# Evacuation order, value products, and the path of the conv rows in the attention stage of an eight-core decoder trunk

## The edit

Four things. TensorE's value products of the chunk before stand at the end of a step, behind the turns of this step's chunk and all list parts. VectorE empties the banks of the parts that ended a step earlier, and copies a finished output out of bank 5 (now a step later), before it takes the step's maximum, not after it; the wait for a decode part names that part's own last product. The following steps of the output (square, variance, power, transpose) stand one or two steps later in the lists. The conv's rows go once per channel block from SBUF to a scratch in device memory (two DMAs), and each half's stack is read from it by four DMAs, where it was 16 from SBUF to SBUF.

```diff
+    scr_g = nc.dram_tensor("scr_g", [8, 2, 32, 4, 2, 286], BF16).ap()
...
-    LAST = NP + 14
+    LAST = NP + 18
...
-            if s - 4 in BATCH:
-                turns.append(("turn", BATCH[s - 4]))
+            if s - 6 in BATCH:
+                turns.append(("turn", BATCH[s - 6]))
...
     def sp_stack(oc, half):
-        sp.wait_ge(*vd.at("glu", oc, 2, 1))
+        if half == 0:
+            sp.wait_ge(*vd.at("glu", oc, 2, 1))
+            for i in range(2):
+                sp.dma_start(out=scr_g[oc, i].rearrange("c p i t -> p c (i t)"), in_=gT[:, oc, 2 * i:2 * i + 2].rearrange("q i t -> q (i t)")).then_inc(
+                    *g_row.mark(oc))
+            sp.wait_ge(*g_row.at(oc))
         if oc + half > 0:
             sp.wait_ge(*mm.at("conv", oc - 1 + half, 1 - half))
         for j in range(4):
             n = 284 if j < 3 else 283
-            for p in range(4):
-                sp.dma_start(out=stk[32 * j:32 * j + 32, p, :, 0:n],
-                             in_=gT[32 * p:32 * p + 32, oc, 2 * half:2 * half + 2, j:j + n]).then_inc(*stk_in.mark(oc, half, j, p))
+            sp.dma_start(out=stk[32 * j:32 * j + 32, :, :, 0:n],
+                         in_=scr_g[oc, half, :, :, :, j:j + n]).then_inc(
+                *stk_in.mark(oc, half, j))
...
     def pool_att():
-            b = BATCH.get(s - 2)
+            b = BATCH.get(s - 3)
...
     def pe_att():
             for part in mine[0:half]:
                 pe_part(*part)
             k = CHUNK_AT.get(s)
+            if k is not None:
+                pe_turn(k)
+            for part in mine[half:]:
+                pe_part(*part)
             if k is not None and k >= 1:
                 pe_values(k - 1)
             elif s == STEP_OF[NC - 1] + 1:
                 pe_values(NC - 1)
-            if k is not None:
-                pe_turn(k)
-            for part in mine[half:]:
-                pe_part(*part)
...
     def act_att():
-            u = UNIT_AT.get(s - 1)
+            u = UNIT_AT.get(s - 2)
...
     def dve_extra(i):
-            dve.wait_ge(*(mm.at("dvself") if i[1] == 31 else mm.at("dv", 2 * i[1] + 1)))
+            dve.wait_ge(*(mm.at("dvself") if i[1] == 31 else mm.at("dv", 4 * i[1] + 3)))
...
     def dve_att():
         for s in range(LAST):
-            if s < NP:
-                dve_peak(s)
-            u = UNIT_AT.get(s)
+            for i in EXTRA[s - 1] if s > 0 else ():
+                dve_extra(i)
+            u = UNIT_AT.get(s - 1)
             if u is not None:
                 dve.wait_ge(*mm.at("PV", LAST_CHUNK[ENDS[u]]))
                 if u >= 4:
                     dve.wait_ge(*po.at("onb", u // 2 - 2))
                 dve.tensor_copy(out=osb[u // 2 % 2][:, u % 2], in_=ps[:, 5, 0:128]).then_inc(*vd.mark("o", u))
+            if s < NP:
+                dve_peak(s)
             u = UNIT_END.get(s - 1)
             if u is not None:
                 dve_unit(u)
                 if u + 2 < 64:
                     dve_query(u + 2)
-            for i in EXTRA[s - 1] if s > 0 else ():
-                dve_extra(i)
-            b = BATCH.get(s - 2)
+            b = BATCH.get(s - 3)
```

More of the change, by code:

```diff
@@ L278, in emit @@
     stk_in = sig("stk_in", 16)
+    g_row = sig("g_row", 16)
     vs_in = sig("vs_in", 16)
```

## What the kernel has to compute

```python
# u = rms_norm(h); q, k, v, gate_a, cu, gate_c = split(u @ w_in)
def diff_attend(q, k, v, q_pos, k_pos, lam):
    s = jnp.einsum("bqhmd,bkhmd->bhmqk", q, k).astype(jnp.float32) * (HEAD_DIM ** -0.5)
    s = jnp.where(k_pos[None, :] <= q_pos[:, None], s, NEG_INF)
    p = jax.nn.softmax(s, axis=-1)
    a = p[:, :, 0] - lam * p[:, :, 1]
    return jnp.einsum("bhqk,bkhe->bqhe", a.astype(v.dtype), v)
...
    o_att = (rms_norm(o, g_subln) * (1.0 - lam_init)).reshape(b, s, ATT_WIDTH) * jax.nn.silu(gate_a)
    ca, cb = jnp.split(cu, 2, axis=-1)
    g = ca * jax.nn.sigmoid(cb)                       # GLU
    c = causal_dwconv(concat([conv_hist, g]), w_dw, b_dw)   # 31 taps, depthwise
    o_conv = (silu(layer_norm(c, g_cln, b_cln)) @ w_pw) * silu(gate_c)
    h = h + concat([o_att, o_conv]) @ w_out
    h = h + sigmoid(rms_norm(h, g_ple) @ w_pg) * (p_l @ w_ple)
```

## The kernel as it stood

| | |
|---|---|
| time, median of 3 runs | 1701.31 us (1693.73 to 1765.75) |
| profiled execution: its own time | 1700.38 us |
| profiled execution: span of its slowest core, core 1 | 1699.3 us |
| spans of the eight cores | 1659.3 to 1699.3 us |
| PE busy (matmuls) | 1291.0 us, 76% |
| DVE busy | 637.4 us, 38% |
| ACT busy | 557.1 us, 33% |
| POOL busy | 359.6 us, 21% |
| chain that ended last, by engine | PE 57%, DVE 12%, issue 8%, DMA 8%, ACT 7%, SP's queue 5% |
| DMA busy share, 1240 to 1270 us | 0.52 |
| PE busy, 880 to 940 us | 44.70 of 60 us, granted clock 0.94 |
| PE busy, 1180 to 1240 us | 37.39 of 60 us, granted clock 0.86 |
| PE busy, 1240 to 1270 us | 17.24 of 30 us, granted clock 0.78 |
| PE busy, 1370 to 1699 us | 288.91 of 329 us, granted clock 0.96 |

### Its profile

How to read it: one execution, slowest core, us unless ns; L and a number is a source line. 1 busy time by engine, 2 the same in 40 slices (tenths; PEclk the granted TensorE clock), 3 DMA queues, 4 the chain that set the end, 5 groups by cost and what they waited for, 6 DMA issues and landing times.

```text
span 1699.3 us, 29958 instructions; the slowest of 8 cores (1659.3 to 1699.3 us)
## 1 busy us (share of the span) xinstructions
PE 1291.0 (76%) x10455; PEld 783.4 (46%) x10455; DVE 637.4 (38%) x1528; ACT 557.1 (33%) x1180; POOL 359.6 (21%) x393
## 2 busy tenths in 40 slices
PE   1467899859899887676787766787655289999985
PEld 0244455536688743434443423344332156655652
DVE  0325310200000046556555545555454432333545
ACT  2226222201122235444444434444423510112233
POOL 0000334313233122323232323232231210000000
PEclk9888999979999999989999778898876689999997
DMA  9665599989999764454554433644332993091013
GB/s 214 190 153 149 111 193 204 181 150 126 153 171 188 148 109 84 81 90 78 90 91 69 77 64 45 107 69 78 65 59 56 180 253 58 11 168 21 1 67 132
DMA packets 112473, 192.73 MB, mean 113 GB/s; under 512 B 25156, under 2 KB 63048, under 8 KB 106312
## 3 DMA queue, kind: packets, MB, share of 16 engines
q0 software_dynamic: 43936, 116.94, 43.8%
q1 hardware_dynamic: 68392, 73.88, 15.4%
HBM read 269.28 MB, written 25.96 MB: 174 GB/s over the span
## 4 chain that ended last, share of the span: by engine, by line
PE 57%; DVE 12%; issue 8%; DMA 8%; ACT 7%; SPq 5%; another core or an unknown queue 2%; POOL 1%; DVEq 0%; ACTq 0%; POOLq 0%
PE ps L468 20%; PE ps L1529 12%; PE ps L1070 5%; PE ps L1105 4%; SPq L925 3%; PE ps L1006 3%; PE ps L1031 3%; ACT pb L285 2%; DMA xb<-x_norm 2%; PE ps L1383 2%; PE ps L1042 2%; DVE uT L709 1%; DMA kc<-cache_kT,idx 1%; DMA o_v<-vst 1%
## 5 line engine op out<-in xcount | busy, mean ns | idle before, releaser
L468 PE MATMUL ps<-uT,wb 128*128 128x342 bf16 (+5 forms) x1536 | 244.9, 318 | 62.1 <-DVE uT L709 30.6
L1197 DVE TENSOR_REDUCE nm<-ps 128x1 f32<-128x1024 f32 (+3 forms) x192 | 191.8, 1000 | 263.8 <-PE ps L1008 82.8
L468 PEld LDWEIGHTS ps<-uT,wb 128*128 128x128 bf16 x1536 | 142.4, 100 | 154.3 <-issue 70.8
L285 ACT ACTIVATE aT<-ps 128x512 bf16<-128x512 f32 (+1 forms) x160 | 92.2, 576 | 337.1 <-PE ps L1031 247.6
L285 ACT ACTIVATE pb<-ps,nm 128x1024 bf16<-128x1024 f32 (+3 forms) x192 | 179.3, 934 | 52.5 <-DVE nm L1197 21.2
L1070 PE MATMUL ps<-uT,wb 128*128 128x512 bf16 (+1 forms) x768 | 165.5, 361 | 30.9 <-DVE dacc L1306 10.0
L444 POOL DMA_INDIRECT kc<-cache_kT,idx x128 | 126.1, 985 | 266.3 <-PE ps L519 193.0
L958 POOL DMA_INDIRECT vc<-cache_v,idx x128 | 122.8, 960 | 222.1 <-PE ps L1085 153.3
L783 DVE COPY sS<-ps 128x32 f32<-128x32 f32 x64 | 12.1, 191 | 356.6 <-PE ps L519 352.3
L1529 PE MATMUL ps<-oT,wf 128*128 128x342 bf16 (+1 forms) x768 | 128.6, 310 | 1.7 <-DVE oT L1473 1.2
L1529 PE MATMUL ps<-gcT,wf 128*128 128x342 bf16 (+1 forms) x768 | 129.3, 311 | 0.0
(11 more groups left out here) (187 smaller groups left out, 1702.1 us busy)
## 6 DMA issues: line engine op xcount, KB each, us to landing
wb<-w_in_sl POOLq DMA_DIRECT2D x28, 1024.0 KB
wf<-w_out_sl POOLq DMA_DIRECT2D x8, 1024.0 KB, 17.8
wf<-w_pg_sl POOLq DMA_DIRECT2D x8, 1024.0 KB, 14.6
stk<-gT SPq DMA_DIRECT2D x192, 35.5 KB
xb<-x_norm SPq DMA_DIRECT2D x8, 764.0 KB, 33.4
xb<-x_norm SPq DMA_DIRECT2D x8, 684.0 KB, 10.6
hT<-x_tok SPq DMA_DIRECT2D x8, 684.0 KB, 30.3
o_yT<-hT SPq DMA_DIRECT2D x8, 684.0 KB, 3.1
```

What stands on the lines that cost most here:

```text
L285: act.activation(out=out, in_=in_, func=func, **kw).then_inc(*ac.mark(*key))
L468: ins = pe.matmul(ps[0:rows, bank(g), 0:n], lhs(c), rhs(c), start=(c == 0), stop=(c == kc_ - 1))
L1197: dve.tensor_reduce(out=nm[:, u % 2, m, p:p + 1], in_=score_view(s, w), axis=AX.X, op=ALU.max, negate=True).then_inc(*vd.mark("nm", s))
```

## Expected

It took TensorE's list in the attention stage, idle about a quarter in short waits, to set the end. Emptying 23, conv rows 14 and turns with clock 4 made 41 us off 1701: 1660 us, 1625 to 1698 in 8 cases of 10.

## Measured

Run time went down by 3.1%.

| | us, median | of the kernel before, same chip | 95% interval |
|---|---|---|---|
| before | 1704.38 | | |
| changed kernel | 1654.26 (1643.86 to 1732.02) | 0.969 | 0.959 to 0.979 |
| changed kernel, once more on another chip | 1655.07 (1638.38 to 1662.54) | 0.978 | 0.972 to 0.984 |

The account below looks back on a forecast made before the run.

Parts of the forecast that it names:

- TensorE sets the end, by a sum of short waits: Attention stage: no engine is full; TensorE, all its work in one list, sets the end and idles about a quarter.
- Emptying: 35 us of waits, two thirds of it gained, 23 us: Attention stage, banks 6 and 7: emptying put into VectorE's idle time saves 23 of TensorE's about 35 us of waits.
- The three largest rows: TensorE's waits for VectorE to empty bank 6 or 7 in the attention stage: 17.1, 10.0 and 7.6 us.
- Conv rows: 5 us for a stack where it took 11.5, 14 us gained: Attention stage, conv rows: four issues instead of sixteen make a stack some 5 us, saving 14 of 26.0 us waited.
- adds a landing, but only ahead of a block's first half: Conv rows' write into memory: a landing added ahead of a block's first half only; no size of its own given.
- Turns and values: 2 us lost, 6 us back by the clock, net 4 us: Attention steps: turns ahead of value products; longer waits for diagonal and bank cost 2 us, clock returns 6, net 4.
- the clock term: TensorE's clock falls less where stalls are shorter; estimated 6 us back.
- Delayed maxima could cost 58 us, 0.3 us in each of 192 steps: Attention steps, strongest way to the other side: maxima behind two or three emptyings delay later scores; 58 us, ending near 1718.

## Afterwards

### Why the prediction was right in the total and wrong in its terms

The main cause of the measured outcome is VectorE's order. In the kernel before, TensorE waited 64.2 us (mean of the cores, attention stage) for VectorE to empty the two banks that the list parts share, while VectorE idled ahead of its maxima (263.8 us on the page). With only the emptying moved ahead of the maximum, the kernel took 1626.62 us, 0.955 of the kernel before, and those waits were 3.5 us. The whole change took 1654.26 us, 0.969 (0.978 when measured again), because the conv rows' new path gives part of this back. Inside the whole change the order is worth less: with the maximum put ahead again in the changed kernel the ratio was 0.990 against 0.978, and the waits for the two banks 33.8 us, since the rest of the change hides about half of them, and the waits for the conv rows fell from 39.4 to 29.2 us as the steps grew longer.

- **"TensorE sets the end, by a sum of short waits": held.** In the run of that one move the stage shrank by 84.4 us, 63.0 us by waits and 21.6 us by busy time.
- **"Emptying: 35 us of waits, two thirds of it gained, 23 us": right mechanism, the term too small.** It gave 60.7 us. The three largest rows were added, but the same wait also stands in many smaller ones, by tile and by line of the waiting matmul: 60.5 us on core 1, 64.2 us in the mean of the cores. And not two thirds of it went, but 95%. VectorE took the emptyings in time in which it had idled. VectorE runs its list in order, so what stands behind a maximum waits for that maximum's scores too. The Trainium skill, "PSUM — Partial Sum Buffer", section "Engine vs sequencer instructions", says that the queues of ScalarE, VectorE and GpSimd are strict FIFO. The trace agrees: the emptying behind the maximum of 1253.38 us started only at 1255.49 us.
- **"Conv rows: 5 us for a stack where it took 11.5, 14 us gained": failed, with the wrong sign.** The step that failed is the write into memory. The prediction named it ("adds a landing, but only ahead of a block's first half") and put it at nothing. In the changed kernel the pair of writes held the reads back by a median of 12.7 us, the reads behind it took 10.2 us from the first issue to the last landing (cores 6 and 7), not 5, and a first half 22.0 us in all; the stack shown of the kernel before took 12.5 us. For second halves, which need no write, the estimate of a stack's time held: 5.7 us. TensorE's waits ahead of first halves went from 18.9 to 37.5 us (mean of the cores, second measurement), those ahead of second halves from 10.0 to 1.9 us, together from 28.9 to 39.4 us. With the orders kept and the rows' path put back they are 23.1 us, and the kernel took 1624.89 us (0.951). In the slow steps of the kernel before, the new path alone cost 0.6% (1.000 to 1.011 is the interval), and with the faster orders 2 to 3%. That fits the lead in TensorE's list, which was argued and not tried: the list puts a conv half at least 5 steps behind the work that its stack waits for, and 5 steps are 17.7 us where 192 steps take 678.8 us and 15.6 us where they take 599.8 us. Both are less than the 22.0 us of a first half and more than 12.5 and 5.7 us. The Trainium skill, "DMA: Bandwidth & Descriptors", section "Anatomy of one DMA — SWDGE (gpsimd) path", gives about 2.0 us as the fixed part of a DMA on GpSimd's path. Here, on SP's queue and beside the gathers of the decode cache, the write shown took 11.41 us to land and the read 7.77 us, and the measurement decides. Whether it is the gathers in the same engines, the memory or the shape of the transfers that makes them long was not tried.
- **"Turns and values: 2 us lost, 6 us back by the clock, net 4 us": the loss held in direction and was too small, and so was the clock term.** With the emptying first, the waits for the diagonal grew by 6.6 us (43.3 to 49.9). The clock in the stage rose from 0.88 to 0.92, and the matmuls' busy time fell by 21.6 us. Putting TensorE's old order back into the changed kernel gave 1659.95 us (0.979), no difference that can be told.
- **"Delayed maxima could cost 58 us, 0.3 us in each of 192 steps": the delay came at about half that size, the cost did not.** From the last product of a step's scores to the start of its maximum the traces have 0.64 us in the mean before and 0.82 us with only the emptying moved ahead (mean over the steps of the six cores whose score products are all recorded). The step became shorter all the same, as 84.4 us less for the stage show.

So 23 + 14 + 4 = 41 us came near the 40 and 50 us between the measured medians by luck, because two errors met. Emptying and clock were counted as 29 us and gave 82 us in the run of the one move (60.7 and 21.6); the rows were counted as 14 us gained and cost 23 us of the stage.

One more wait grew that no term held: the one for the decode cache's values, nearly absent before. With only the emptying moved it is 2.8 us in the mean of the cores, with all orders and the old rows 14.2 us, in the changed kernel 17.3 us (second measurement). What sets it apart between these kernels was not tried.

What stays open: why a first half's reads, right behind the write, take 10.2 us where a second half's take 5.7 us, and whether an earlier write would keep the second halves' gain without the first halves' loss.

### What to carry to other kernels

Where two engines each run their list in order, put what frees a shared buffer ahead of what waits for the other engine's next product; it costs little if the freeing engine idles there, and alone it was worth 4.5% here. Size a kind of wait by all its rows, over every line and tile that it appears under, not by the largest three. Fewer issues paid here only where no extra trip stood ahead of them: count from the first issue to the last landing, the trip through memory included, under the traffic of that stage, and hold it against the lead that the schedule gives, which shrinks as the steps get faster.

### What the runs showed of the hardware

The granted clock is part of the gain: with only the emptying moved ahead of the maximum, the same matmuls of the stage took 473.3 us instead of 494.9 us, at a granted clock of 0.92 instead of 0.88 of full speed. In the changed kernel the DMA share of the stage was about a half (0.52 on core 1), and in it a pair of writes of 143 KB each from SBUF to device memory took 11.41 us to land in the stretch shown; SP stood 76.1 us in 7 such waits in the changed kernel's profile:

```profile
SPq L926 <- DMA scr_g<-gT: 76.1, 7, 15.7
```

The first stage, which the change doesn't touch, ended at 605.6 us in the mean of the cores in the kernel before, at 622.2 us in the changed kernel's first profile and at 607.7 us in its second. A comparison of two profiles alone would have put these 16.6 us on the change.
